# A hybrid decoder block on one core: the final gain's products between experts 15 and 16, and the first transfers in three parts

### What is the reference?

```python
h    = rmsnorm(x, g_norm_mix)
proj = h @ w_in                                  # (256, 2304): q | k | v | u
attn = sliding_window_attention(q, k, v, sinks, rel_bias_table)
ssm  = s5_mixer(u, ...)                          # diagonal complex state space, GELU, half-GLU
x    = x + concat(rmsnorm(attn), rmsnorm(ssm)) @ w_out
x    = x + hierarchical_moe(rmsnorm(x))          # 32 experts of 2048 -> 512 -> 2048, 2 per token
out  = rmsnorm(x, g_final)
```

### Which lines change?

The four products that spread the gain stand ahead of expert 16 instead of expert 30, and ScalarE's four copies with them. For that, TensorE's loop over pairs of experts is cut in two, with experts 16 and 17 written out between them (expert 16 has the wait for the copies), and ScalarE's loop over experts is cut in two. x and w_in's first piece come in parts of 4, 4 and 8 chunks, with one semaphore less; ScalarE scales chunks 0 to 3 after the first part, chunks 6 and 7 (VectorE 4 and 5) after the second.

```diff
-X_PARTS = (slice(0, 2), slice(2, 4), slice(4, 8), slice(8, DC))
+X_PARTS = (slice(0, 4), slice(4, 8), slice(8, DC))
...
+        MIDDLE = 16
...
             for i, ks in enumerate(X_PARTS):
                 sp.dma_start(hT[:, ks, :], a["x_t"][:, ks, :]).then_inc(first_pair[i], 16)
-                sp.dma_start(slot3(0, DC)[:, ks, :], a["w_in"][0, :, ks, :]).then_inc(first_pair[i] if i < 3 else landed[0], 16)
+                sp.dma_start(slot3(0, DC)[:, ks, :], a["w_in"][0, :, ks, :]).then_inc(first_pair[i] if i < 2 else landed[0], 16)
...
-            for i, cs in ((0, (0, 1)), (1, (2, 3)), (2, (6, 7))):
+            for i, cs in ((0, (0, 1, 2, 3)), (1, (6, 7))):
                 sc.wait_ge(first_pair[i], 32)
                 for c in cs:
                     scaled_chunk(c)
...
-            sc.wait_ge(first_pair[3], 16)
+            sc.wait_ge(first_pair[2], 16)
...
-            with sc.Fori(1, LAST - 1) as e:
+            with sc.Fori(1, MIDDLE) as e:
                 silu(e, scale_at[0:64, bass.ds(e, 1)])
                 hidden_and_rows(e)
             sc.wait_ge(gain_mm, 4)
             for n in range(4):
                 nc_s.copy(g_fin[n // 2][:, 512 * (n % 2):512 * (n % 2) + 512], psum[:, 4 + n, :]).then_inc(gain_out, 1)
-            silu(LAST - 1, scale_at[0:64, LAST - 1:LAST])
-            hidden_and_rows(LAST - 1)
+            with sc.Fori(MIDDLE, LAST) as e:
+                silu(e, scale_at[0:64, bass.ds(e, 1)])
+                hidden_and_rows(e)
...
-            v.wait_ge(first_pair[2], 32)
+            v.wait_ge(first_pair[1], 32)
...
                 for k in range(DC):
-                    if k in (0, 2, 4):
-                        pe.wait_ge(first_pair[k // 2], 32)
+                    if k in (0, 4):
+                        pe.wait_ge(first_pair[k // 4], 32)
...
             def gain():
                 pe.wait_ge(gain_in, 32)
-                pe.wait_ge(summed, 8 * (LAST - 1))
+                pe.wait_ge(summed, 8 * MIDDLE)
...
-            with pe.Fori(2, LAST - 1, 2) as e:
+            with pe.Fori(2, MIDDLE, 2) as e:
                 expert(e, EVEN)
                 expert(e + 1, ODD)
             gain()
-            expert(LAST - 1, EVEN, True)
+            expert(MIDDLE, EVEN, True)
+            expert(MIDDLE + 1, ODD)
+            with pe.Fori(MIDDLE + 2, LAST - 1, 2) as e:
+                expert(e, EVEN)
+                expert(e + 1, ODD)
+            expert(LAST - 1, EVEN)
             last_expert()
```

More of the change, by code:

```diff
@@ L214, in hymba_block @@
         x_in, x_again = [sem("x_in0"), sem("x_in1")], sem("x_again")
-        w_second, first_pair = sem("w_second"), [sem(f"first_pair{i}") for i in range(4)]
+        w_second, first_pair = sem("w_second"), [sem(f"first_pair{i}") for i in range(3)]
         first_in, small_in, c_in, t5_in = sem("first_in"), sem("small_in"), sem("c_in"), sem("t5_in")
```

### What did one profiled run look like?

The page is one execution under the profiler, slowest core; times in us unless marked ns, Lnnn a source line. Parts: engine busy times, 40 slices in busy tenths (PEclk is TensorE's granted clock), DMA queues, the critical chain, the costliest instruction groups (busy, mean ns, idle before and its releaser), DMA issues.

```text
span 1296.0 us, 15151 instructions
## 1 busy us (share of the span) xinstructions
PE 1190.2 (92%) x5772; PEld 610.7 (47%) x5772; DVE 486.7 (38%) x828; ACT 285.1 (22%) x509; POOL 79.0 (6%) x89
## 2 busy tenths in 40 slices
PE   7999999999999989898988899898998899898995
PEld 6889887888743333333333333333333333333332
DVE  6895355755722223222222223232222222232224
ACT  5956455535410000000000000000000000000103
POOL 1320001200000000000000000000000000000001
PEclk9999999999999989999999999999999999999998
DMA  9413634564879999999999999999999999999993
GB/s 351 162 66 88 118 121 163 227 230 199 350 307 430 428 428 427 427 428 429 428 429 429 429 429 429 429 429 429 428 428 429 428 429 428 428 428 388 430 416 155
DMA packets 39249, 455.37 MB, mean 351 GB/s; under 512 B 5389, under 2 KB 7726, under 8 KB 11184
## 3 DMA queue, kind: packets, MB, share of 16 engines
q1 hardware_dynamic: 38944, 454.52, 85.0%
q10 hardware_dynamic: 272, 0.39, 0.2%
HBM read 452.41 MB, written 2.49 MB: 351 GB/s over the span
## 4 chain that ended last, share of the span: by engine, by line
PE 47%; DMA 42%; DVE 5%; ACT 2%; issue 1%; SPq 1%; DVEq 0%; ACTq 0%
DMA ring_mem<-in_w_up 42%; PE psum L1837 20%; PE psum L1503 5%; PE psum L1862 3%; PE psum L1711 2%; PE psum L1713 2%; PE psum L1712 2%; PE psum L1661 2%; PE psum L1838 1%; PE psum L1792 1%; PE psum L1905 1%; SPq L399 1%; ACT arena L700 1%; DMA ring_mem<-in_w_in 1%; PE psum L1874 1%
## 5 line engine op out<-in xcount | busy, mean ns | idle before, releaser
L1837 PE MATMUL psum<-ring_mem,arena 128*64 128x512 f32 x752 | 350.4, 622 | 60.7 <-DMA ring_mem<-in_w_up 60.7
L1838 PE MATMUL psum<-ring_mem,arena 128*64 128x512 f32 x752 | 351.1, 623 | 0.0
L1837 PEld LDWEIGHTS psum<-ring_mem,arena 128*64 128x64 f32 x752 | 104.9, 143 | 285.7 <-issue 285.7
L1862 PE MATMUL psum<-ring_mem,arena 128*64 128x512 f32 x992 | 227.3, 612 | 0.8 <-DVE arena L1416 0.8
L1388 DVE SCALAR_TENSOR_TENSOR arena<-psum,arena 64x512 f32<-64x512 f32 x32 | 24.2, 757 | 480.5 <-ACT arena L862 480.5
L1394 DVE TENSOR_TENSOR arena<-psum,arena 128x512 f32<-128x512 f32 x248 | 151.2, 681 | 10.0 <-PE psum L1875 9.0
L1862 PEld LDWEIGHTS psum<-ring_mem,arena 128*64 128x64 f32 x992 | 70.2, 141 | 142.3 <-issue 141.3
L862 ACT ACTIVATE arena<-psum,arena 64x512 f32<-64x512 f32 x32 | 21.8, 682 | 494.7 <-PE psum L1838 480.8
L1398 DVE TENSOR_TENSOR y_lo<-psum,y_hi 128x512 fp32r<-128x512 f32 x64 | 41.3, 686 | 176.1 <-ACT y_hi L869 173.7
L1837 PE MATMUL psum<-arena 128*64 128x512 f32 x240 | 105.4, 592 | 0.0
L1838 PE MATMUL psum<-arena 128*64 128x512 f32 x240 | 105.4, 592 | 0.0
(11 more groups left out here) (370 smaller groups left out, 1199.3 us busy)
## 6 DMA issues: line engine op xcount, KB each, us to landing
ring_mem<-in_w_down SPq DMA_DIRECT2D x62, 2048.0 KB, 18.2
ring_mem<-in_w_gate SPq DMA_DIRECT2D x46, 2048.0 KB, 16.1
ring_mem<-in_w_up SPq DMA_DIRECT2D x46, 2048.0 KB, 20.5
arena<-in_w_gate SPq DMA_DIRECT2D x15, 2048.0 KB, 16.1
arena<-in_w_up SPq DMA_DIRECT2D x15, 2048.0 KB, 20.5
ring_mem<-in_w_out SPq DMA_DIRECT2D x8, 2048.0 KB, 8.0
ring_mem<-in_w_in SPq DMA_DIRECT2D x7, 2048.0 KB, 9.1
arena<-in_x SPq DMA_DIRECT2D x4, 1024.0 KB, 13.3
```

The costliest lines, as they stand in the source:

```text
L1837: g = mm(psum[0:64, 0, :], rows[:, 8 * half + c, :], wg[:, c, :], start=st, stop=sp_)
L1838: u = mm(psum[64:128, 0, :], rows[:, 8 * half + c, :], wu[:, c, :], start=st, stop=sp_)
L1862: last = mm(psum[64 * (n % 2):64 * (n % 2) + 64, 2 + n // 2, :], hid[:, 2 * half + c, :], w[:, c, 512 * n:512 * n + 512], start=(half == 0 ...
```

### What were the times without the change?

| what | before |
|---|---|
| time, median of 3 runs | 1296.11 us (1295.75 to 1296.72) |
| the profiled execution's own time | 1297.75 us |
| its span | 1296.0 us |
| TensorE matmul busy | 1190.2 us (92%) |
| VectorE / ScalarE busy | 486.7 us / 285.1 us |
| bytes moved, mean rate | 455.37 MB, 351 GB/s |
| rate in most slices behind 388 us | 428 to 430 GB/s |
| rate from 3 to 10 us, per us | 289, 326, 209, 152, 258, 309, 340 GB/s |
| rate from 10 to 13 us, per us | 430, 434, 426 GB/s |
| products of the gain | 8 records, 587 ns each, 1227.6 to 1229.0 us |

### Faster or slower?

Run time stayed within half a per cent, down by 0.24%.

The changed kernel took 1296.28 us (median of 20 runs, 1294.06 to 1299.13), and the kernel before, measured beside it again, 1299.88 us (20 runs, 1295.75 to 1301.79). The ratio is 0.9976, with a 95% interval of 0.9967 to 0.9985: about 3.1 us faster.

A forecast was written before the change was run, and what follows sets the result against it. Experts from 2 on were taken as bound by weight transfers at 428 GB/s, the tail by compute. From 1296.1 us, -1.9 (gain products) and -0.5 (start) gave 1293.7 us, between 1292.2 and 1295.0.

The forecast's parts named there:

- The start's term: Start: four bigger transfers instead of six may land 0 to 2 us sooner, TensorE has 0.49 us to give; -0.5 us.
- the products ahead of expert 16 cost nothing: Ahead of expert 16: gain products fall where TensorE waits for weights anyway, about 2 us per expert; queue should not empty.
- their 1.92 us in the tail come back whole: Tail, between expert 29's down and expert 30's gate products: weights come before they are asked for; term one, -1.9 us.
- The way to the other side: Start: later first product exceeds TensorE's 0.49 us slack, parts land no sooner; gives back 1.9 us or more, 1296.5 us.

### Why was the prediction right in direction and wrong in its sizes?

**The main cause of the measured outcome is the start.** With the three parts alone the kernel was 2.2 us faster (ratio 0.9983, interval 0.9972 to 0.9993); with the gain's products alone moved it was 0.6 us faster (0.9995, 0.9984 to 1.0007); the change with both gave 0.9976 (0.9967 to 0.9985), and the two ratios multiply to 0.9978. The forecast, 2.4 us faster, had the direction, but put 1.9 us on the products and 0.5 us on the start. That its sum lies near the 3.1 us measured is luck: one term was too large and the other too small.

**The start's term was mis-sized, and this is the step that failed most.** It was put at 0.5 us and measured 2.2. The 0.5 came from the doubt whether bigger transfers land sooner, and from the fear that TensorE, starting later and with 0.49 us to give, would take the rest. VectorE's chain began at 10.2 to 10.6 us in the five traces with the new parts and whole transfers, and at 12.4 to 13.0 us in the four with the old transfers, among them one with the new waits (12.61 us); so the transfers do it, not the waits. SyncE issues these transfers 0.47 us apart, and two fewer ahead of the one that counts put its issue at 2.70 us instead of 3.65; its flight was 7.8 us instead of 8.6. That longer rows shorten the flight rests on one trace with rows of 4 KB and as many transfers as before (VectorE at 11.90 us). The earlier issue could have been read beforehand: the issues stood in the trace of before at steps of 0.47 us:

```profile
2.70 0.43 SPq L348 DMA_DIRECT2D ring_mem<-in_w_in  x1
3.18 0.43 SPq L347 DMA_DIRECT2D arena<-in_x_t  x1
3.65 0.43 SPq L348 DMA_DIRECT2D ring_mem<-in_w_in  x1
```

TensorE's later start cost almost nothing: its first product came at 8.63 us instead of 5.70, but before it had waited for data between the parts anyway, and the first piece's products ended at 24.59 us instead of 24.48. Its later waits, 0.21, 0.51 and 0.49 us by 75 us, are gone, and the products behind VectorE's chain begin at 72.97 instead of 74.74. With that TensorE and VectorE's chain have come level. In three of the five traces with the new transfers TensorE runs from its first product to these products without a wait and sets the time itself (with the three parts alone VectorE began at 10.35 us instead of 10.63, and the products at 72.98 all the same); in the other two it waits 0.4 us for VectorE.

**That the products ahead of expert 16 cost nothing fits what was measured for one set of them.** The transfers went on at 428 GB/s around them, and with every gap filled the move gave 1.87 us of their 1.92. Done four times over there, they made the kernel 5.1 us longer than the changed one, nearly the 5.8 us added; its trace, of a fast run, shows 2.7 us of that as lost transfer time, and the rest is not explained. So the place does not take in four sets; two and three were not tried.

**That their 1.92 us in the tail come back whole was not found in the kernel as it is.** The step assumed an undisturbed tail: each expert at 25.8 us, as the one trace then known had it. In other runs the granted clock falls to its lower level for about 3.5 us behind an expert's short gaps, 1.6 us per fall; the changed kernel's trace has three such falls in the tail, that of before none. Moved alone, the products gave 0.6 us, and 0.6 us again with the new waits and the old transfers (0.9995, 0.9985 to 1.0005), though in both of these traces the start was late as well, by 0.5 and 0.8 us. With every short gap filled, so that no fall was left in the tail of either trace, the same move gave 1.87 us (1297.94 against 1296.07 us). So the tail is TensorE's alone and the arithmetic of 1.92 us holds at the full clock. That falls take back a part of it in the kernel as it is fits the traces: without the products in the tail, the last full step, from expert 30's silu to expert 31's, had a fall in four of five traces of kernels without fills, and with one set of them there in none of two. But these are few, and both intervals of the products' move still hold 1.9 us: how much the falls take back, and how much the start, is not settled.

**The level was off too, and this put the time outside the range.** The forecast of 1293.7 us (1292.2 to 1295.0) was counted from 1296.11 us, the median of three runs that lay low; over 20 runs the kernel before takes 1299.88 us, 3.8 us more. The measured 1296.28 us lies above the range although the gain was larger than forecast. With the short gaps filled the spread fell from 5 to 6 us to 3.1 to 3.3, so a good part of it goes with the clock's falls, and three runs that agree to 1 us did not show it.

**The way to the other side did not come in the changed kernel.** A later first product that delays TensorE beyond its 0.49 us of slack, with transfers that land no sooner, was the rival; the products behind VectorE's chain began 1.8 us sooner, not later. With the new waits and the small transfers of before it did come, at less than half its price: TensorE's first product came at 10.65 us and the products at 75.52, 0.8 us later than before.

### What carries over to other kernels?

At the start of a kernel, count the transfers ahead of the one that the critical engine waits for, at the step between issues that the trace shows, and look at the length of their rows: the bytes in front may be the same and the landing still move by nearly 2 us. Then look which engine sets the time behind it: here TensorE came level with VectorE, and more of the same would gain little. Work put where an engine waits for weights anyway can be free, but only in a small amount: here one set of products cost nothing that could be measured, and four sets cost 5.1 us. Repeating the work there measures that. In a stretch that an engine's own time sets, price a saving at the clock that most runs have, and take the base from enough runs to see the falls.

### What did the runs show of the hardware?

- Behind short gaps TensorE's clock fell in some traces and not in others: from 1244 to 1248 us of the changed kernel TensorE was busy 3.32 of 4 us, and the clock behind was 0.57 on average over 4 us; in the kernel before it was busy 3.42 of the same 4 us and the clock stayed at 1.00. Each fall made an expert 1.6 us longer. With the gaps filled none came in the tail of two traces.
- Products with a contraction over one row did not hold the clock up although TensorE was busy without a break: sixteen of them in a row (32 records) ahead of expert 30 took 9.35 us instead of 7.7, and the clock stayed at 0.50 until 1243 us, into full products. Four of them (1.92 us) ahead of expert 30 showed no fall of their own.
- Four transfers over 64 partitions with rows of 4 KB took 0.57 to 0.60 us each to issue, and the next one, over 128 partitions, 0.58; in the other kernels those over 128 partitions with the same rows took 0.42 to 0.43 us when they came first.
- With as many transfers ahead of it, the one that VectorE waits for let it start at 11.90 us with rows of 4 KB (one trace), and at 12.38 to 13.00 us with rows of 2 KB; with two transfers fewer and rows of 4 KB, at 10.17 to 10.63 us.
- The span of one and the same kernel varied by 5 to 6 us from run to run (5.1 us for the changed kernel, with a mean granted clock between 0.963 and 0.974); with the gaps filled, by 3.1 to 3.3 us at 0.991 to 0.997.
